# The first three weight panels behind a norm run together, in six stages of a transformer kernel

## The edit

In three stages (`mlp1_up`, `w_lat`, `w_up`) a third panel joins the first two. It is split before the bridge starts, into space that is not in use yet (`spare`), and its product follows four tiles behind the others (`lag`). The fourth and fifth panel are split when both first panels are done. In all six stages the passes on a tile's rounded half (high and low weights) run when that half is made, and only the third pass waits for its low half. At the last tile of the stages without a spare buffer only the first panel does so. The merged bridge has its panel splits in other places: ScalarE splits the first panel before the first root and the second behind it; VectorE makes the first panel's low half behind the first reciprocal. The order of the three passes is changed everywhere.

```diff
     def product(self, pe, j, k, high, low, todo=(0, 1, 2)):
...
-        passes = ((high, act.high), (high, act.low), (low, act.high))
+        passes = ((high, act.high), (low, act.high), (high, act.low))
...
-    parts, ahead = 2, 2
+    parts, joint = 2, 2 + len(spare)
+    lag = 4 // max(1, len(spare))
...
+    def turn(ph, j):
+        if ph is not phases[0] or j >= joint:
+            return j
+        return j + len(spare) if j < parts else j - parts
...
+            def later(i):
+                if i < parts:
+                    return joint + i
+                return i + parts if i >= joint else len(jobs)
...
+                    pe.wait_ge(split.sem, ph.split0 + joint)
+                    def behind(k, *extra):
+                        for j in extra:
+                            if k == 0:
+                                ph.open(pe, j)
                             last = ph.product(pe, j, k, *halves_of(ph, j))
                             if k == ph.kcs[0] - 1:
                                 last.then_inc(done.sem, 1)
+                    for j in range(parts):
+                        ph.open(pe, j)
+                    for k in range(ph.kcs[0]):
+                        pe.wait_ge(*bridge.scaling.rounded(k))
+                        ending = k == ph.kcs[0] - 1
+                        early = range(1 if ending and not spare else parts)
+                        for j in early:
+                            ph.product(pe, j, k, *halves_of(ph, j), (0, 1))
+                        if k >= lag:
+                            behind(k - lag, *range(parts, joint))
+                        pe.wait_ge(*bridge.scaling.fed(k))
+                        for j in range(parts):
+                            last = ph.product(pe, j, k, *halves_of(ph, j), (2,) if j in early else (0, 1, 2))
+                            if ending:
+                                last.then_inc(done.sem, 1)
+                    for j in range(parts, joint):
+                        for k in range(ph.kcs[0] - lag, ph.kcs[0]):
+                            behind(k, j)
...
-                        eng.wait_ge(done.sem, ph.done0 + j + 1 - parts)
+                        if spare and joint <= i < joint + parts:
+                            eng.wait_ge(done.sem, ph.done0 + parts)
+                        elif i < parts or i >= joint:
+                            eng.wait_ge(done.sem, ph.done0 + j + 1 - parts)
...
-                    bridge.scalar(eng, lambda: [part(i) for i in range(ahead)])
+                    for i in range(parts, joint):
+                        part(i)
+                    bridge.scalar(eng, in_turn(part))
...
-                    bridge.vector(dve, lambda: [part(i) for i in range(ahead)])
+                    for i in range(parts, joint):
+                        part(i)
+                    bridge.vector(dve, in_turn(part))
...
     def scalar(self, eng, weights):          # MergedBridge
+        weights(1)
         self.first.scalar(eng)
-        weights()
+        weights(1)
         self.root.scalar(eng)
...
         self.first.vector(dve)               # MergedBridge.vector
+        weights(1)
         dve.wait_ge(*self.first.ready())
         grow(0)
         grow(1)
         add(0)
-        weights()
+        weights(1)
         grow(2)
```

More of the change, by code:

```diff
@@ L16 @@
+import itertools
 from contextlib import ExitStack
@@ L195, with __init__ @@
 class Phase:
-    def __init__(self, name, act, tokens, evict, nt, kcs=(DT,), k0=0, m=P, fresh=None, side=None, bufs=4, sums=None, paired=False):
+    def __init__(self, name, act, tokens, evict, nt, kcs=(DT,), k0=0, m=P, fresh=None, side=None, bufs=4, sums=None, paired=False,
+                 front=()):
+        self.front = front
         self.name, self.act, self.tokens, self.evict, self.nt, self.kcs, self.k0 = name, act, tokens, evict, nt, kcs, k0
@@ L215, in place @@
         ps, r = self.core.psum, slice(0, self.m)
+        if n < len(self.front):
+            return ps[r, self.front[n], 0:self.tokens]
         if self.tokens > 512:
@@ L223, in open, with product @@
             pe.wait_ge(*self.evicted_before(n))
-    def product(self, pe, j, k, high, low):
+    def product(self, pe, j, k, high, low, todo=(0, 1, 2)):
         nc, act, wide = self.core.nc, self.act, self.tokens > 512
@@ L230, in product @@
         cols = slice(k * self.m, (k + 1) * self.m)
-        passes = ((high, act.high), (high, act.low), (low, act.high))
-        for i, (w, x) in enumerate(passes):
+        passes = ((high, act.high), (low, act.high), (high, act.low))
+        for i in todo:
+            w, x = passes[i]
             first = chunk == 0 and k == 0 and i == 0
@@ L309, in result, with gemm_split @@
         return 0 if j == self.jobs - 1 else None
-def gemm_split(core, phases, sides=None, bridge=None, woven=None, derived=(), loads=(), early=None):
+def gemm_split(core, phases, sides=None, bridge=None, woven=None, derived=(), loads=(), early=None, spare=()):
     nc, stream = core.nc, core.stream
-    parts, ahead = 2, 2
+    parts, joint = 2, 2 + len(spare)
+    lag = 4 // max(1, len(spare))
     high, split = counter(core, "weights_high"), stream.split
@@ L356, in halves_of @@
         def halves_of(ph, j):
+            if spare and ph is phases[0] and parts <= j < joint:
+                return tuple(t[:, 0:ph.panels.size(j)] for t in spare[j - parts])
             at = (ph.first + j) % parts
@@ L374, in _, with in_turn @@
                         sides.load(sp, ph.side[j])
-                    sp.wait_ge(split.sem, ph.split0 + j + 1)
+                    sp.wait_ge(split.sem, ph.split0 + turn(ph, j) + 1)
                     stream.load(sp, ph.first + j + stream.AHEAD)
+            def later(i):
+                if i < parts:
+                    return joint + i
+                return i + parts if i >= joint else len(jobs)
+            def in_turn(part):
+                todo = iter(range(parts))
+                return lambda n=parts: [part(i) for i in itertools.islice(todo, n)]
             @block.tensor
@@ L391, in _ @@
                                 last.then_inc(done.sem, 1)
+                    for j in range(parts):
[16 more added lines that the diff above has]
+                            behind(k, j)
                 for i, (ph, j) in enumerate(jobs):
-                    if bridge is None or i >= 2:
+                    if bridge is None or i >= joint:
                         if j == 0 and ph.ready is not None:
@@ L397, in _ @@
                             pe.wait_ge(*ph.chunks[j])
-                        pe.wait_ge(split.sem, ph.split0 + j + 1)
+                        pe.wait_ge(split.sem, ph.split0 + turn(ph, j) + 1)
                         ph.products(pe, j, *halves_of(ph, j)).then_inc(done.sem, 1)
@@ L426, in _ @@
                     if ph.rows or n is None:
-                        part(i + ahead)
+                        part(later(i))
                     if n is not None:
@@ L445, in part @@
                         hi, lo = halves_of(ph, j)
-                        dve.wait_ge(high.sem, ph.high0 + j + 1)
+                        dve.wait_ge(high.sem, ph.high0 + turn(ph, j) + 1)
                         nc.vector.tensor_tensor(lo, raw_of(ph, j),
@@ L1009, in fed, with rounded @@
         return self.finished.sem, self.finished0 + k + 1
+    def rounded(self, k):
+        return self.cast.sem, self.cast0 + k + 1
 class Bridge:
@@ L1421, in fed, with rounded @@
         return self.low.sem, self.at["mix_low"] + k + 1
+    def rounded(self, k):
+        return self.high.sem, self.at["mix_high"] + k + 1
     def sync(self, sp):
@@ L3596, in mlp @@
                 start = ahead(s3, sides.space)
+                spare = [tuple(t[:, 0:2, :].rearrange("p k t -> p (k t)") for t in (hidden[1].high, hidden[1].low))] if layer else []
                 sides.fence = start.scaling.fed(DT - 1)
@@ L3614, in mlp @@
                           for (w, g), pick in zip(mlp_order(groups), picks)]
-                gemm_split(core, phases, sides, bridge=start, derived=derived)
+                gemm_split(core, phases, sides, bridge=start, derived=derived, spare=spare)
                 return sums
@@ L3824, in build @@
                     bridge=start, woven=woven, loads=[(rotation.raw, io["positions"].to_broadcast([P, SEQ]))],
-                    early=(X[:, 0, SEQ:T0], io["causal_bias"][:, 0, 2 * P:4 * P]))
+                    early=(X[:, 0, SEQ:T0], io["causal_bias"][:, 0, 2 * P:4 * P]),
+                    spare=[tuple(t[:, :, :].rearrange("p k t -> p (k t)") for t in (KS.high, KS.low))])
             MIX = core.sb(s, "mix", [P, DT, SEQ])
@@ L3851, in build @@
                 Phase("w_down", G, SEQ, VectorEviction(core, lambda n, psum: nc.vector.scalar_tensor_tensor(
-                    X[:, n, 0:SEQ], psum, col(gate2, n), X[:, n, 0:SEQ], ALU.mult, ALU.add)), DT, kcs=(8, 8, 6))], bridge=start)
```

(2 more changed lines are left out.)

## The computation

```python
def rms_norm(x, g):
    y = x * lax.rsqrt(jnp.mean(x * x, axis=-1, keepdims=True) + 1e-6)
    return y * g

# first and second layer, behind their mixers
x = x + gt1 * rms_norm(y, norm_g[i, 1])
h = rms_norm(x, norm_g[i, 2]) * (1 + sc2) + sh2
x = x + gt2 * rms_norm(jnp.square(jax.nn.relu(h @ w1)) @ w2, norm_g[i, 3])

# third layer
h = rms_norm_2(x, g_mix_norm) * (1.0 + sc1) + sh1
proj = h @ w_in
...
h2 = rms_norm_2(x, g_ffn_norm) * (1.0 + sc2) + sh2
u = causal_depthwise_conv(h2 @ w_up, w_conv, b_conv)
gate, val = jnp.split(u, 2, axis=-1)
x = x + g2 * ((jax.nn.silu(gate) * val) @ w_down)
```

## The kernel as it stood

| | |
|---|---|
| time, median of 3 runs (us) | 2908.01 (2904.05 to 2910.32) |
| profiled execution: time, span (us) | 2915.27, 2913.5 |
| TensorE matmul busy (PE) | 2668.3 us, 92% |
| VectorE busy (DVE) | 1803.3 us, 62% |
| ScalarE busy (ACT) | 1163.3 us, 40% |
| low half of a panel, L447 on VectorE | 333 times, mean 1075 ns |
| high half of a panel, L412 on ScalarE | 333 times, mean 937 ns |
| low half of a tile, L987 on VectorE, first and last start in `mlp1_up` | 1827.9 and 1839.3 us |
| the same in `w_lat`, and in `w_up` | 2202.1 and 2213.5, 2538.0 and 2548.1 us |
| granted TensorE clock, mean of the span | 0.953 |

### One profiled run, no edit

How to read it: one execution, slowest core, us unless ns; L and a number is a source line. 1 busy time by engine, 2 the same in 40 slices (tenths; PEclk the granted TensorE clock), 3 DMA queues, 4 the chain that set the end, 5 groups by cost and what they waited for, 6 DMA issues and landing times. The chain is left out here.

```text
span 2913.5 us, 66580 instructions
## 1 busy us (share of the span) xinstructions
PE 2668.3 (92%) x29368; PEld 2323.9 (80%) x29368; DVE 1803.3 (62%) x2834; ACT 1163.3 (40%) x1813; POOL 33.9 (1%) x46
## 2 busy tenths in 40 slices
PE   8999989999999899588888877899998999899998
PEld 4977989999998698477777776788886776688887
DVE  6656875655545745478888855755567545566642
ACT  5226443222222533355555524433334447444421
POOL 0011000000000000000000000000000000000000
PEclk9999989999997799799999998899998999899999
DMA  7320224333422222300100013455532120222232
GB/s 264 129 88 30 87 91 131 123 122 129 136 92 91 81 92 80 129 23 27 32 26 27 27 35 102 150 192 176 176 116 76 37 75 2 73 94 94 98 96 81
DMA packets 90081, 271.61 MB, mean 93 GB/s; under 512 B 9586, under 2 KB 14834, under 8 KB 89716
## 3 DMA queue, kind: packets, MB, share of 16 engines
q1 hardware_dynamic: 85236, 257.67, 27.0%
q10 hardware_dynamic: 4608, 10.49, 1.0%
HBM read 251.60 MB, written 16.52 MB: 92 GB/s over the span
## 5 line engine op out<-in xcount | busy, mean ns | idle before, releaser
L447 DVE TENSOR_TENSOR weights_low<-raw_weights,weights_high 128x1024 fp32r<-128x1024 f32 (+2 forms) x333 | 357.3, 1075 | 697.0 <-ACT weights_high L412 696.3
L412 ACT ACTIVATE weights_high<-raw_weights 128x1024 fp32r<-128x1024 f32 (+2 forms) x333 | 311.4, 937 | 950.9 <-PE psum L237 921.1
L237 PE MATMUL psum<-mlp_in_high,weights_high 128*128 128x512 f32 (+1 forms) x1120 | 372.1, 369 | 21.6 <-DVE mlp_in_low L987 16.4
L237 PE MATMUL psum<-mlp_in_high,weights_low 128*128 128x512 f32 (+1 forms) x1120 | 370.5, 368 | 0.0
L237 PE MATMUL psum<-mlp_in_low,weights_high 128*128 128x512 f32 (+1 forms) x1120 | 370.5, 368 | 0.0
L237 PEld LDWEIGHTS psum<-mlp_in_high,weights_high 128*128 128x128 f32 x1120 | 209.2, 190 | 49.6 <-issue 17.6
L237 PE MATMUL psum<-hidden_high,weights_low 128*128 128x384 f32 (+1 forms) x768 | 229.5, 352 | 0.0
L237 PE MATMUL psum<-hidden_low,weights_high 128*128 128x384 f32 (+1 forms) x768 | 229.5, 352 | 0.0
L237 PE MATMUL psum<-hidden_high,weights_high 128*128 128x384 f32 (+1 forms) x768 | 229.4, 352 | 0.0
L237 PEld LDWEIGHTS psum<-mlp_in_low,weights_high 128*128 128x128 f32 x1120 | 209.4, 190 | 24.4
L237 PEld LDWEIGHTS psum<-mlp_in_high,weights_low 128*128 128x128 f32 x1120 | 209.2, 190 | 24.3
(11 more groups left out here) (509 smaller groups left out, 5160.7 us busy)
## 6 DMA issues: line engine op xcount, KB each, us to landing
raw_weights<-in_mlp_w SPq DMA_DIRECT2D x96, 512.0 KB, 4.3
mod_space<-in_ada SPq DMA_DIRECT2D x56, 512.0 KB, 3.7
pool_u<-in_ada SPq DMA_DIRECT2D x56, 512.0 KB, 3.7
raw_weights<-in_w_up SPq DMA_DIRECT2D x44, 512.0 KB, 3.2
raw_weights<-in_mlp_w SPq DMA_DIRECT2D x64, 256.0 KB, 3.2
work<-in_ada SPq DMA_DIRECT2D x21, 512.0 KB, 5.1
raw_weights<-in_w_down SPq DMA_DIRECT2D x16, 512.0 KB, 3.5
raw_weights<-in_w_in SPq DMA_DIRECT2D x12, 512.0 KB, 4.2
```

The lines of the kernel that those rows point to most:

```text
L237: last = nc.tensor.matmul(out[:, a, :] if wide else out, w[:, cols], x[:, at, t0:t1], start=first, stop=final)
L412: nc.scalar.activation(halves_of(ph, j)[0], raw_of(ph, j), ACT.Copy).then_inc(high.sem, 1)
L447: nc.vector.tensor_tensor(lo, raw_of(ph, j), hi.bitcast(F32), ALU.subtract).then_inc(split.sem, 1)
```

## Forecast, written ahead of the run

TensorE was taken to set the end where the change acts. Minus 5.4 (pauses), 1.4 (start), 2 (pass order) and about 0.8 us (clock) summed to minus 9.6 us, 2898.4; predicted 2898.5 us, range 2891 to 2906.

## On the chip

Change in run time: -0.32%.

The kernel takes 2901.60 us (median of 8 runs, 2894.19 to 2908.10) where it took 2908.01 us (8 runs, 2904.05 to 2914.49). The ratio is 0.9968, with a 95% interval of 0.9954 to 0.9982, which is 9.3 us less (5.2 to 13.4); the two medians are 6.4 us apart. The forecast was 2898.5 us.

What follows compares the result with a forecast made beforehand.

Steps and rivals of the forecast that it cites:

- The pauses: Second MLP, `w_lat`, `w_up`: TensorE's wait of 1.79, 1.77 and 1.79 us for the third panel's split is covered, minus 5.4 us.
- Splits ahead of the root make the tiles 0.9 us later: Merged norms: ScalarE splits two panels, 1.99 us, before the table load; VectorE loses one split; tiles some 0.9 us later.
- The earlier start: TensorE starts 1.65 us earlier on the rounded tile; net 0.7 us in second MLP and `w_lat`, nothing in `w_up`: minus 1.4 us.
- Since TensorE is behind the tiles, its start counts, not the feed: Second MLP, `w_lat`, `w_up`: TensorE runs behind the tiles, so its net earlier start counts in full, minus 1.4 us.
- 0.7 us in each of the other three stages: Stages with only the new pass order: four passes fewer behind the last tile's low half, about 0.7 us each, minus 2 us.
- The clock: Clock fall behind the old pause in two stages, 1.7 us each, up to 3.4 us; a fourth counted, about 0.8 us.

## Looking back

### Why the prediction was right

The forecast was 2898.5 us, 9.6 us less; the kernel took 2901.6 us, 6.4 us less by the medians and 9.3 us (5.2 to 13.4) by the ratio. The main cause of the gain is that TensorE no longer stands still in three stages behind a norm. Before, it stood 1.79 us in each for the third panel's split; now that panel is split ahead of the norm, and the fourth panel's split (2.3 us) runs under what is left of the third. Up to their fifth panel the three stages are 6.2 us shorter than in the second profile of the kernel before, and 6.8 us shorter by an estimate that clears both kernels' profiles of the granted clock. With a pause put back behind the third panel (2.47 us, longer than the old one), and nothing else changed, the kernel took 2914.1 us, where the kernel before took 2909.4 us beside it.

Point by point:

- **The pauses, forecast at minus 5.4 us: right.** TensorE's idle time between its first matmul and the fifth panel fell from 1.79 us to 0.19, 0 and 0 us, 5.2 us in sum. With the third panel, but every pass waiting for the low half again, the stages were 2.5 us shorter than in the second profile of the kernel before (3.5 us by the estimate): 5.2 us of pauses less the 2.7 us that the splits ahead of the root delay the start.
- **Splits ahead of the root make the tiles 0.9 us later: right.** The first tile's low half came 0.89 us later in the second MLP, 0.75 in `w_lat` and 1.08 in `w_up`. VectorE gave one split's time back in the first two, as forecast.
- **The earlier start, forecast at minus 1.4 us net: right in kind, 0.4 us too much in size.** TensorE started 0.62 and 0.75 us sooner in the second MLP and `w_lat`, and 0.35 us later in `w_up`, where no change was forecast: minus 1.0 us.
- **"Since TensorE is behind the tiles, its start counts, not the feed": wrong for two panels in two of the stages, and true once the third panel is there.** In the second profile of the kernel before, TensorE had caught up by the last tile in the second MLP and in `w_lat`: it began that tile 0.13 and 0.10 us after its low half was made. With two panels and the earlier passes it began the stage 1.57 and 1.44 us sooner than there, but reached the third panel only 0.52 and 0.40 us sooner, as the last low half set the end. The third panel gives it work for that time: in the changed kernel it has no wait from the sixth of the eight tiles on. In `w_up` it was behind the tiles throughout, as forecast.
- **Each half alone.** Without the third panel the kernel took 2904.0 us, with the third panel but not the earlier passes 2906.4 us, where the kernel before took 2909.4 us. Neither is clear of the noise: both intervals of the ratio take in 1.
- **0.7 us in each of the other three stages (opening, first MLP, token shift), as four passes fewer stand behind the last low half, minus 2 us: right in size; the count of passes was not, nor the whole cause in one stage.** They gained 0.70, 0.76 and 1.06 us, 2.5 us in sum, and with every pass waiting for the low half the first MLP was back (43.53 us to its third panel, against 43.58 before and 42.82 after). Two passes fewer wait, not four: of the six, the first panel's two on the rounded half run ahead. In the opening and the first MLP a pass is two matmuls 0.17 us apart, so that is four matmuls and 0.7 us. In the token shift it is two matmuls, 0.45 us; the rest goes with the clock. In the 10 us up to the last low half its granted clock was 0.50 in both profiles before, so that TensorE came behind the tiles, and 0.77 and 0.94 in the two after; with every pass waiting for the low half it was 0.50 again.
- **Given back, not forecast: 1.04 us.** In the second MLP the sixth panel comes late, as its split waits on ScalarE behind evictions and on VectorE behind a modulation step; from fifth to sixth panel it is 6.48 us instead of 5.44. This wait of 0.87 to 0.88 us is in every profile with the third panel and in none without it.
- **The clock, counted at 0.8 of 3.4 us: the caution was right.** The fall behind the old pause is not part of the kernel's schedule. A second profile of the same kernel had the same pauses and no fall (granted clock 1.00 where it had been 0.82), and was 4.45 us shorter in the three stages. In these three stages the clock fell behind four of twelve pauses (1.76 to 2.47 us, in four profiles, one of them with the pause put back), and in the same places of three profiles without them never.

The sum of what was measured, 6.8 + 2.5 - 1.0 = 8.3 us (7.7 us with the 6.2 us as measured), lies between the two measures of the gain. Against the 9.6 us forecast, 0.4 us too much for the start and the 1.0 us given back were partly offset by 0.5 us more in the other three stages. The first two profiles differ by 14.8 us, and 4.45 us of that is the clock in these stages. Over the whole span the means of 0.953 and 0.955 would make 6.5 us of half speed (2913.5 x 0.047 less 2898.7 x 0.045), but that can't all be taken off: some of it falls where TensorE waits anyway, and in the token shift the change itself brought the clock up sooner. Whoever had read the gain from those two profiles would have overstated it.

### What to carry to other kernels

Where an engine that sets the pace meets a buffer that is freed only by its own last work, the whole refill stands bare; one more buffer, filled in time that another wait leaves free and used with a lag, hides it. An earlier start helps such an engine only if it has work enough not to catch up with its feed, so look at both ends of the stage before counting it. And compare stages, not whole profiles, and take the clock out of each before giving a difference to the change: here it was worth 4.45 us between two profiles of one kernel.

### What the runs showed of the hardware

The fall of TensorE's clock behind a short pause comes and goes. In the three stages of the third panel it fell after two of nine pauses of 1.76 to 1.79 us and after two of three of 2.46 to 2.47 us; in the second MLP of the first profile of the kernel before, a granted clock of 0.82 over 9.5 us cost 9.5 x 0.18 = 1.7 us. The other three stages behind a norm keep their pause ahead of the third panel in both kernels, 1.40 to 1.43 us in the opening and the first MLP and 1.76 to 1.77 us in the token shift. In all seven profiles the clock was 1.00 in the 10 us behind each of these 21. The half-speed stretch at the start of a stage varied as well, in the same kernel and stage: in the second MLP, TensorE had a mean clock of 0.79 and of 0.91 in the 14 us from its first matmul on in the two profiles of the kernel before.

Matmuls of 128x512 with a weight load before each started 0.227 us apart at the full clock of 2.4 GHz and 0.427 us apart at 1.2 GHz. The Trainium skill, "TensorE: Matmul & The Clock Gate", section "Back-to-back issue gap", gives about 512 / 1.2 = 427 ns for a single gap at the lower level, which these traces repeat. At the higher level it gives 512 / 2.4 + 2.5 = 216 ns for a single one and about 131 ns in a sustained stream of weight-load and matmul pairs; the 0.227 us measured here is 5% above the first and far above the second.
